# Reordering the work around two attention loops of a two-layer diffusion-transformer block

## What was changed

In both loops the modulation columns (DVE) come earlier: in MLA ahead of the maximum of the same unit, in GQA in the even unit rather than the odd one behind it; ACT copies a tile's rows ahead of the other copies of the unit, and PE turns them ahead of the query projection. In GQA the pieces of the next queries' projection start two units earlier, the rotation writes to bank G_Q in place of G_T, and the three rope instructions of DVE are spread over three units. The output projection is cut into parts (`wo_part`): for its first two column blocks, seven of eight input blocks are accumulated in the last units of the loop and just behind it, and the first weight tiles are loaded and split earlier; it goes round four banks in place of two. In the first expert of the MoE three small pieces of work (`weigh`, `turn_picks`, and their counterparts) move one item later.

```diff
@@ -391,6 +391,7 @@
...
         M_T, M_PV, M_Q, M_KV = (2, 3), 4, 5, 6
+        WO_BANKS = ((5, 6, 0, 1), (5, 0, 1, 3))
@@ -491,17 +492,20 @@
...
             for n in range(PAIRS):
+                if n == PAIRS - 2:
+                    sp.wait_ge(m["w_lo"], 4 * MW_RING)
+                    tile_cols(BASE_WO0, w_o0[0], 0, 256)
+                if n == PAIRS - 1:
+                    sp.wait_ge(m["w_lo"], 4 * PAIRS)
+                    tile_cols(BASE_WO0 + 1, w_o0[0], 256, 256)
                 for j in range(2):
...
                     load(mw_raw[:, n - 1, :], mla_w[n + MW_RING - 1], mw_in[n + MW_RING - 1])
-            sp.wait_ge(m["w_lo"], 4 * PAIRS)
-            c0 = 0
-            for k, cols in enumerate(WO_COLS_0):
-                tile_cols(BASE_WO0 + k, w_o0[0], c0, cols)
-                c0 += cols
+            for k in range(2, 4):
+                tile_cols(BASE_WO0 + k, w_o0[0], 256 * k, 256)
@@ -540,10 +544,12 @@
...
                     q_weights(3)
+                if j == 9:
+                    sp.wait_ge(qw_lo, 2 * 4)
+                    for k in range(3):
+                        tile_cols(BASE_WO1 + k, w_o1[0], 256 * k, 256)
                 ada_tile(1, ADA_FIRST + j, ADA_MLA + j)
-            sp.wait_ge(qw_lo, 2 * 4)
-            for k, cols in enumerate(WO_COLS_1):
-                tile_cols(BASE_WO1 + k, w_o1[0], 256 * k, cols)
+            tile_cols(BASE_WO1 + 3, w_o1[0], 256 * 3, 256)
             sp.wait_ge(split_lo, BASE_WO1 + len(WO_COLS_1))
@@ -816,7 +822,7 @@
...
                     mla_w_hi(n + 2, (1, 2, 4).index(step))
-                if u == M_UNITS - 2:
+                if u == M_UNITS - 6:
                     act.wait_ge(m["proj"], 4 * PAIRS)
@@ -905,7 +911,7 @@
...
                 if n:
-                    act.wait_ge(g["proj"], 2 * n)
+                    act.wait_ge(g["proj"], 2 * n - 1 + j)
                 act.copy(w_hi[:, Q_SLOT, 0:2048].rearrange("p (k n) -> p k n", k=KC)[:, :, j * P:(j + 1) * P],
@@ -940,22 +946,25 @@
...
                 n, step = divmod(u, 8)
+                if u >= 2 and u % 2 == 0:
+                    g_ada_rows(u // 2 - 1)
                 if u % 4 == 0 and u:
...
                 g_p(u)
-                if u >= 2 and u % 2 == 0:
-                    g_ada_rows(u // 2 - 1)
-                if step == 4 and n < 3:
+                if step == 2 and n < 3:
                     q_scale(n + 1)
...
                     g_exp(u + 2)
-                if step in (4, 5) and n < 2:
-                    q_split(n + 2, step - 4)
+                if step in (2, 3) and n < 2:
+                    q_split(n + 2, step - 2)
+                if u == G_UNITS - 7:
+                    act.wait_ge(g["proj"], 8)
+                    split(BASE_WO1, KC * WO_COLS_1[0])
+            g_ada_rows(ADA_GQA - 1)
             g_o_hi(H // 2 - 1)
-            g_ada_rows(ADA_GQA - 1)
             act.wait_ge(g["pv"], H // 2)
-            for k in range(3):
+            for k in range(1, 3):
                 split(BASE_WO1 + k, KC * WO_COLS_1[k])
@@ -1044,7 +1053,7 @@
...
                         m_split(e, s + M_AHEAD)
-                    if first and s == 2:
+                    if first and s == 3:
                         put_copies()
@@ -1237,10 +1246,10 @@
...
                     mla_o_lo(n - 1)
+                if u % 2 == 0 and u:
+                    mla_ada_cols(u // 2 - 1)
                 if u + 2 < M_UNITS:
                     mla_max(u + 2)
-                if u % 2 == 0 and u:
-                    mla_ada_cols(u // 2 - 1)
                 if step == 0 and n:
@@ -1259,7 +1268,7 @@
...
                     mla_w_lo(n + 2, (1, 2, 4).index(step))
-                if u == M_UNITS - 2:
+                if u == M_UNITS - 5:
                     lo_of(BASE_WO0 % SLOTS, KC * WO_COLS_0[0], BASE_WO0 + 1)
@@ -1291,7 +1300,7 @@
...
                         dve.wait_ge(wo[layer]["done"], mc + 1)
-                        add_out(layer, mc, B[mc % 2], parts, 2, wo[layer]["added"])
+                        add_out(layer, mc, B[WO_BANKS[layer][mc % 4]], parts, 2, wo[layer]["added"])
                         mc += 1
@@ -1376,11 +1385,15 @@
...
-            def q_rope(n):
+            def q_rope_sin(n):
                 dve.wait_ge(g["rot"], n + 1)
-                dve.tensor_tensor(g_rot[:, :, :], B[G_T][:, :].rearrange("p (j t) -> p j t", j=2), cs_gqa[:, 1],
+                dve.tensor_tensor(g_rot[:, :, :], B[G_Q][:, :].rearrange("p (j t) -> p j t", j=2), cs_gqa[:, 1],
                                   ALU.mult).then_inc(g["rope"], 1)
+
+            def q_rope_cos(n):
                 dve.tensor_tensor(gq[:, n % 2], gq[:, n % 2], cs_gqa[:, 0], ALU.mult).then_inc(g["rope"], 1)
+
+            def q_rope_add(n):
                 dve.wait_ge(g["rope"], n * 3 + 2)
@@ -1389,7 +1402,9 @@
...
             k_double()
-            q_rope(0)
+            q_rope_sin(0)
+            q_rope_cos(0)
+            q_rope_add(0)
             for j in range(2):
@@ -1397,18 +1412,25 @@
...
                 n, step = divmod(u, 8)
-                if step == 5 and n < 3:
-                    q_rope(n + 1)
                 if u % 4 == 0 and u:
...
                     g_max(u + 2)
-                if u >= 3 and u % 2:
+                if u >= 2 and u % 2 == 0:
                     g_ada_cols(u // 2 - 1)
+                if n < 3:
+                    if step == 3:
+                        q_rope_sin(n + 1)
+                    elif step == 4:
+                        q_rope_cos(n + 1)
+                    elif step == 5:
+                        q_rope_add(n + 1)
                 if u + 2 < G_UNITS:
                     g_rsum(u + 2)
-                if step in (6, 7) and n < 2:
-                    qw_low(n + 2, step - 6)
+                if step in (5, 6) and n < 2:
+                    qw_low(n + 2, step - 5)
+                if u == G_UNITS - 6:
+                    lo_of(BASE_WO1 % SLOTS, KC * WO_COLS_1[0], BASE_WO1 + 1)
             g_o_lo(H // 2 - 1)
@@ -1416,7 +1438,7 @@
...
             dve.wait_ge(s_mod, 16)
-            wo_phase(1, BASE_WO1, WO_COLS_1, 1, 0, [])
+            wo_phase(1, BASE_WO1, WO_COLS_1, 1, 1, [])
             root("n12", TL)
@@ -1775,15 +1797,42 @@
...
             mla_scores(1)
+            def wo_part(layer, base, mc, k0, k1, yh, yl, nt):
+
+                n, cs = base + mc // 2, slice(mc % 2 * P, (mc % 2 + 1) * P)
+                if mc % 2 == 0 and k0 == 0:
+                    pe.wait_ge(split_hi, n + 1)
+                    pe.wait_ge(split_lo, n + 1)
+                wh, wl = slot_view(w_hi, n % SLOTS, KC, 256), slot_view(w_lo, n % SLOTS, KC, 256)
+                for kc in range(k0, k1):
+                    last = three(B[WO_BANKS[layer][mc % 4]][:, 0:nt], wh[:, kc, cs], wl[:, kc, cs], yh[:, kc, 0:nt],
+                                 yl[:, kc, 0:nt], kc == 0, kc == KC - 1)
+                if k1 == KC:
+                    last.then_inc(wo[layer]["done"], 1)
+
+            def mla_wo(mc, k0, k1):
+                if k0 == 0:
+                    pe.wait_ge(m["o_lo"], PAIRS - 1)
+                wo_part(0, BASE_WO0, mc, k0, k1, h_hi, h_lo, T)
+
+            def gqa_wo(mc, k0, k1):
+                pe.wait_ge(g["o_lo"], k1)
+                wo_part(1, BASE_WO1, mc, k0, k1, o_hi, o_lo, TL)
+
+            MLA_WO = {M_UNITS - 4: (0, 0, 4), M_UNITS - 3: (0, 4, 7), M_UNITS - 2: (1, 0, 3)}
             for u in range(M_UNITS):
...
                     mla_pv(n - 1)
+                if u == 0:
+                    mla_q_proj(1, 0)
                 mla_turn(u)
...
                     mla_scores(u + 2)
+                if u in MLA_WO:
+                    mla_wo(*MLA_WO[u])
                 if n + 1 < PAIRS:
-                    if step == 0:
+                    if step == 0 and u:
                         mla_q_proj(n + 1, 0)
@@ -1797,6 +1846,10 @@
...
             mla_pv(PAIRS - 1)
+            mla_wo(1, 3, 7)
+            pe.wait_ge(m["o_lo"], PAIRS)
+            for mc in range(2):
+                wo_part(0, BASE_WO0, mc, 7, 8, h_hi, h_lo, T)
@@ -1804,27 +1857,13 @@
...
-            def out_proj(layer, base, cols, yh, yl, nt, sum_one, heads):
-                mc = 0
-                for k, w in enumerate(cols):
-                    n = base + k
-                    pe.wait_ge(split_hi, n + 1)
-                    pe.wait_ge(split_lo, n + 1)
-                    wh, wl = slot_view(w_hi, n % SLOTS, KC, w), slot_view(w_lo, n % SLOTS, KC, w)
-                    for j in range(w // P):
-                        if mc >= 2:
-                            pe.wait_ge(wo[layer]["added"], mc - 1)
-                        for kc in range(KC):
-                            if heads and mc == 0:
-                                pe.wait_ge(m["o_hi"], kc + 1)
-                                pe.wait_ge(m["o_lo"], kc + 1)
-                            last = three(B[mc % 2][:, 0:nt], wh[:, kc, j * P:(j + 1) * P],
```

(62 more changed lines are left out.)

## The computation

```python
for i in range(DEPTH):
    mod_l = (sc @ ada_w[i] + ada_b[i]).reshape(b, 6, 1, d)      # 24 tiles of 256 columns per layer
    h_l = _modulate(_rmsnorm(x, norm_g[i, 0]), mod_l[:, 0], mod_l[:, 1])
    y_l, y_c = _mla(...) if i == 0 else _swa(...)               # both end in "@ w_o"
    x = x + mod_l[:, 2] * y_l
    h_l = _modulate(_rmsnorm(x, norm_g[i, 1]), mod_l[:, 3], mod_l[:, 4])
    out = _swiglu(tokens, ...) if i == 0 else _moe(tokens, ...)
    x = x + mod_l[:, 5] * out[:n_lat].reshape(b, s, d)
return _rmsnorm(x, final_norm_g)
```

## The kernel as it stood

| what | value |
|---|---|
| median of 3 runs | 1529.94 us (1521.8 to 1538.88) |
| the profiled execution's own time | 1526.51 us |
| its span in the profile | 1524.7 us |
| PE busy | 1377.8 us (90%) |
| DVE busy | 785.3 us (52%) |
| ACT busy | 682.4 us (45%) |
| chain that ended last | PE 76%, DVE 10%, DMA 6%, issue 4%, ACT 4% |

### Its profile

One profiled execution on the slowest core, in us unless ns is written; L12 is line 12 of the kernel. 1 busy time (PEld: TensorE's weight loads), 2 busy tenths in 40 slices (PEclk: granted clock), 3 DMA queues, 4 the chain that ended last, 5 costly groups with the idle time before them and its releaser, 6 DMA issues.

```text
span 1524.7 us, 21733 instructions
## 1 busy us (share of the span) xinstructions
PE 1377.8 (90%) x8011; PEld 1129.0 (74%) x8012; DVE 785.3 (52%) x1135; ACT 682.4 (45%) x1008; POOL 172.7 (11%) x145
## 2 busy tenths in 40 slices
PE   5979898797999999999888867889999999999887
PEld 2756666475888888888664435888998998898886
DVE  1555555245233343333634433347887887886443
ACT  3355656424121122122444433447676676666332
POOL 0012223101312213031012220000000000000000
PEclk9989999898999999999898887679999999999998
DMA  9314434642332342313124335139888889888340
GB/s 366 139 44 141 157 128 139 194 111 56 102 92 80 89 125 80 105 58 101 56 81 141 111 111 189 74 127 314 308 313 320 315 305 317 315 309 307 113 152 30
DMA packets 119669, 251.99 MB, mean 165 GB/s; under 512 B 7968, under 2 KB 81952, under 8 KB 118560
## 3 DMA queue, kind: packets, MB, share of 16 engines
q1 hardware_dynamic: 119584, 250.81, 48.4%
HBM read 249.74 MB, written 1.05 MB: 164 GB/s over the span
## 4 chain that ended last, share of the span: by engine, by line
PE 76%; DVE 10%; DMA 6%; issue 4%; ACT 4%; SPq 0%; POOL 0%; ACTq 0%; DVEq 0%; POOLq 0%
PE bank L1572 72%; DMA m_raw<-in_moe 4%; DVE m_lo L1428 3%; ACT m_hi L968 1%; PE bank L1711 1%; DMA first_w<-in_ada 1%; DVE nmax L1159 1%; PE bank L1929 1%; DVE sq L1101 1%; DVE mraw L1356 1%; DMA raw<-in_mla_w_dkv 1%; DMA ada_raw<-in_ada 1%; PE bank L2003 1%; DVE h_lo L1094 1%; PE bank L2072 0%
## 5 line engine op out<-in xcount | busy, mean ns | idle before, releaser
L1428 DVE TENSOR_TENSOR m_lo<-m_raw,m_hi 128x1536 fp32r<-128x1536 f32 (+1 forms) x192 | 309.8, 1620 | 112.2 <-ACT m_hi L968 110.9
L968 ACT CAST m_hi<-m_raw 128x1536 fp32r<-128x1536 f32 (+1 forms) x192 | 263.3, 1374 | 148.1 <-DMA m_raw<-in_moe 83.1
L1572 PE MATMUL bank<-h_hi,w_hi 128*128 128x512 f32 (+1 forms) x544 | 214.0, 393 | 11.7 <-DVE h_lo L1094 11.7
L1572 PE MATMUL bank<-h_lo,w_hi 128*128 128x512 f32 (+1 forms) x544 | 210.7, 387 | 0.0
L1572 PE MATMUL bank<-h_hi,w_lo 128*128 128x512 f32 (+2 forms) x544 | 205.6, 385 | 0.0
L1572 PE MATMUL bank<-m_hi,xg_hi 128*128 128x384 f32 (+1 forms) x448 | 149.3, 333 | 2.5 <-issue 2.3
L1572 PE MATMUL bank<-m_lo,xg_hi 128*128 128x384 f32 (+1 forms) x448 | 146.5, 327 | 0.0
L1572 PE MATMUL bank<-m_hi,xg_lo 128*128 128x384 f32 (+1 forms) x448 | 146.3, 326 | 0.0
L1075 DVE TENSOR_TENSOR w_lo<-raw,w_hi 128x2048 fp32r<-128x2048 f32 (+4 forms) x49 | 112.5, 2302 | 52.8 <-ACT w_hi L845 33.4
L1572 PEld LDWEIGHTS bank<-h_hi,w_hi 128*128 128x128 f32 x544 | 103.8, 191 | 40.4 <-issue 13.8
L1572 PEld LDWEIGHTS bank<-h_lo,w_hi 128*128 128x128 f32 x544 | 103.8, 191 | 22.3 <-issue 0.8
(11 more groups left out here) (256 smaller groups left out, 2623.6 us busy)
## 6 DMA issues: line engine op xcount, KB each, us to landing
m_raw<-in_moe SPq DMA_DIRECT2D x144, 768.0 KB, 5.7
ada_raw<-in_ada SPq DMA_DIRECT2D x80, 512.0 KB, 4.6
m_raw<-in_moe SPq DMA_DIRECT2D x48, 512.0 KB, 3.6
raw<-in_ffn_w_gate_up SPq DMA_DIRECT2D x44, 512.0 KB, 4.9
first_w<-in_ada SPq DMA_DIRECT2D x8, 1024.0 KB, 16.2
mw_raw<-in_mla SPq DMA_DIRECT2D x8, 640.0 KB, 6.4
raw<-in_ffn_w_down SPq DMA_DIRECT2D x8, 576.0 KB, 4.6
raw<-in_ffn_w_down SPq DMA_DIRECT2D x12, 384.0 KB, 3.4
```

The costliest lines, as they stand in the source:

```text
L968: act.copy(m_hi[:, slot, 0:size], m_raw[:, slot, 0:size]).then_inc(mo["w_hi"], 1)
L1428: dve.tensor_tensor(m_lo[:, slot, 0:cut], m_raw[:, slot, 0:cut], m_hi[:, slot, 0:cut].bitcast(f32), ALU.subtract).then_inc(mo["w_lo"], 1)
L1572: return pe.matmul(out_, lhs, rhs, start=start, stop=stop, skip_group_check=True)
```

## Timing with the edit

New time over old: 0.9645, so faster.

The changed kernel takes 1474.86 us (median of 4, 1470.61 to 1476.94) beside 1530.82 us before: a ratio of 0.9645, 95% interval 0.9614 to 0.9675, or 56 us. The profiled execution took 1476.12 us, its span is 1474.3 us, 50.4 us under the span of before.

What follows compares the result with a forecast made beforehand. Both attention loops were taken as bound by TensorE's fixed order, which stands still for short waits. About 46 us of idle time and 9 us of clock go, 7 us return: 1530 - 46 - 9 + 7 = 1482 us, range 1455 to 1508.

Steps and rivals of the forecast that it cites:

- The columns, 13 us of idle time in the first attention and 16 us in the second: Both attention loops: columns made a unit earlier remove about 13 of 18.0 us and 16 of 24.1 us of TensorE's waits.
- The rotation in its own bank, 4.9 us, and the early first weights, 3.6 us: Second attention: own bank for the rotation and early output weights take away waits of 4.9 + 3.6 = 8.5 us.
- The output projection moved into the loops, 6 us in the first and 3 us in the second: Fills about 6 of the 8.7 us at the first attention loop's end, and gives perhaps 3 us in the second.
- The clock, 9 us: 850 to 950 us: smaller gaps win back half of an 18.5 us full-speed shortfall, 9 us; nothing kept for the first loop.
- The 7 us set against it for gaps that open elsewhere: An allowance of 7 us, added back to the forecast time, for gaps that open elsewhere.
- The other side, 1555 us,: Early rows and columns delay softmax; 0.7 us net per some 35 modulation tiles, lower clock: about 1555 us; slower: chance 0.03.
- only starts earlier: Experts' stage: bound by its weight stream, so it only starts earlier.

## Review

### Why the prediction was right in its total and wrong in most of its terms

The prediction was 1482 us (1455 to 1508); 1474.9 us was measured. The direction was right, and so was the main cause, its largest term; the sizes of most parts were not, and that the total came within 7 us is in part luck: of the 48 us forecast, 46 - 7 = 39 were idle time that goes and 9 the clock. Measured in the two profiles, TensorE's idle time fell by 27.8 us and its busy time, on the same matmuls, by 22.6 us.

The main cause of the measured 56 us is the place of the modulation columns. With rows, turns and columns put back alone the kernel took 1504.7 us, 29.8 us more than the changed one; with their new order alone it took 1494.2 us, 35.5 us less than before. TensorE's wait for the columns in the second attention fell from 24.1 to 1.9 us, and came back to 24.1 when the order was undone. Second comes the place of the next queries: undone alone, 1495.1 us, 20.3 us more. The output projection begun in the loops gave nothing that can be measured: undone alone, 1476.3 us.

**The columns, 13 us of idle time in the first attention and 16 us in the second.** Right as the main cause, too large as idle time. The new order alone took 22.5 us of idle time and 15.1 us of busy time from the whole profile; undone alone it gave back 18.3 and 5.8 us. So 29 us of idle time was forecast and 18 to 23 us came; the clock made up the rest. With the columns alone the second attention got 25.5 us shorter (185.9 to 160.4), of which 13.0 us was idle time (41.8 to 28.8) and the rest a busier clock; the first ended 5.6 to 10.2 us earlier, by which of two profiles of the same code one takes. The prediction also had the columns a unit earlier in both loops; in the first they only moved ahead of another instruction of VectorE in the same unit.

**The rotation in its own bank, 4.9 us, and the early first weights, 3.6 us.** The wait for the rotation did go, and the wait for the first weights shrank from 3.6 to 1.2 us. But the rotation's wait was put down as all that the queries' new place would bring, and that is the step that failed most: the queries brought 20.3 us. In the second attention they were worth 13.9 us, 9.4 of idle time and 4.6 of clock. The bank is about half of it, as far as one profile of each kernel can tell: with the rotation back in the transposes' bank, and the projection still early, that stretch grew by 6.5 us. The rest comes with the pieces of projection standing earlier. Beside the 5.6 us for the rotation, the waits for modulation tiles (10.8 to 8.0 us) and for a tile's rows (3.4 to 1.0 us) fell with the queries' new place. The last 4 to 5 us of the queries' 20.3 lie in the experts' stage, where TensorE waited 13.9 us for the low part of the experts' weights in place of 8.7. That stage took 539.4 to 541.6 us in the three kernels with the rotation in its own bank and 542.1 to 546.6 us in the five with it in the transposes' bank. No run shows by what way the bank would act there, and each is one profile: the cause is open.

**The output projection moved into the loops, 6 us in the first and 3 us in the second.** Wrong in its result. In the first attention TensorE was idle for 54.8 us with it and 55.2 us without, so of the 6 us it filled less than 1 us net; that the stage ended 4.5 us later without it is busy time, and 4.6 us is what two profiles of the same code differ by. In the second the stretch was 1.2 us shorter without it, and idle time 2.6 us smaller. The wait for the first weights fell from 4.4 to 1.2 us, but its weights are loaded ahead of a modulation tile, and TensorE then waited 4.66 us for that tile and ran on at half speed. Waits for modulation tiles rose from 2.6 to 8.0 us. The prediction asked what would be filled and did not ask what the earlier loads stand in front of.

**The clock, 9 us.** The mechanism was right, the size too small. From the first scores of the second attention to the last matmul of its output projection TensorE was busy 18.4 us less on the same matmuls. That the clock can do this by itself was shown on the kernel before: with 140 useless transposes placed in its waits, which made no result come sooner, it got 15.4 us faster (1513.0 us; ratio 0.9907, 0.9876 to 0.9938), the loop's clock rose from 0.84 to 0.95, and its own matmuls took 127.1 us in place of 144.2. The forecast read the clock over 850 to 950 us only and took half of the shortfall; it stood at 0.86 from 775 to 850 us as well. It also counted the shortfall over the whole 100 us, idle time included: of TensorE's busy time alone, 0.14 x 38.4 + 0.23 x 37.0 = 13.9 us were short there, not 18.5. Counted so over all of the second attention and its projection, an estimate from the granted clocks gives 0.16 x 115.6 + 0.14 x 28.7 = 22.5 us before and 0.03 x 102.0 = 3.1 us after, a difference of 19.4 us beside the 18.4 measured. The Trainium skill, "TensorE: Matmul & The Clock Gate", Part 1, puts it so: "the default state is throttled, and activity releases the throttle." The traces agree: the transposes of a unit took 1.12 us behind a wait of 2.64 us and 0.66 us when that wait was filled.

**The 7 us set against it for gaps that open elsewhere.** Too small. In the second attention the waits for modulation tiles (2.5 to 8.0 us) and for normalised blocks (5.0 to 7.5 us) rose by 8.0 us. In the first a wait of 6.2 us for a weight's low part is new and the waits for the keys' low part rose from 0.8 to 4.7 us, while one of 3.6 us for a normalised block went. The 6.2 us come of a query projection put ahead of the first unit's transpose, before its weight's low part exists; put back, that wait went and the first attention ended 2.2 us earlier.

**The other side, 1555 us,** by rows and columns holding up the softmax chain: seen only on a small scale. Waits for normalised blocks rose by 2.5 us in the second attention. In the first the columns do hold up VectorE's work for the keys: the 4.7 us for their low part stand in the kernel with the columns' new order alone too, and are 0.2 us with that order undone. The experts' stage "only starts earlier": true within 2.4 us (544.0 to 541.6).

### What to carry to other kernels

Where a side chain (here matmul, copy, transpose, reduce, next matmul) goes through engines that also serve the main chain, put each link at the first place of its engine's order where its input is ready; a few places decided 30 us here. Price every wait of TensorE twice, once as idle time and once as half-speed work behind it, and read the clock over the whole stage. Before loads are moved earlier, look at which load is queued behind them.

### What the runs showed of the hardware

Work added to a kernel can make it faster: ten groups of 14 transposes of 1.69 us each, put where TensorE had waited 2.1 us and more, took 15.4 us off 1528.4 us.

In the loop of the second attention before, with recurring waits of 2 to 4 us for the columns, the granted clock was 0.84; after, where those waits were 0.4 us at most and those for normalised blocks 1.4 us at most, beside one of 4.7 us for a modulation tile, it was 0.97. In the short stretch behind that stage, router and sorting of tokens (34 us, TensorE busy 28 to 29 us of it), it stayed at 0.54 to 0.58 in every kernel, whatever was done ahead of it. In the kernel before:

```profile
960.60:994.60 34.00, 28.72 (x156) 27.25 (x155) 13.82 (x40) 16.23 (x27) 0.00 (x0) 0.56 0.14 47
```

So the busy share of a stretch does not tell its clock by itself here: the loop of before, with TensorE busy for 76% (115.55 of 153 us), had 0.84, this stretch with 84% had 0.56. What holds it down there was not tried.
